# Mixture-of-experts encoder on one core: the expert loop written out, gather and scatter placed inside the neighbouring experts' chunk streams

### Which function is being tuned?

```python
def swiglu(a, w_gate, w_up, w_down):
    return (jax.nn.silu(a @ w_gate) * (a @ w_up)) @ w_down

def moe_swiglu(a, w_router, w_gate, w_up, w_down):
    logits = jnp.einsum('nd,de->ne', af, w_router)
    top_logits, top_idx = lax.top_k(logits, TOP_K)      # 2 of 8
    gates = jax.nn.softmax(top_logits, axis=-1)
    ...
    # every expert: its tokens through swiglu, times the gate, added to the tokens' rows
    out = jnp.zeros((n, d)).at[slot_tok].add(ys * slot_gate[:, None])
```

### What was edited?

The loop over experts becomes eight copies in a row, each with its two bodies under an `If`, whose conditions are all read once ahead of the first; the semaphore counts are constants, and the chunks have one running number. `RAW` goes from 6 to 5, `SPLIT` from 3 to 4, and ScalarE and VectorE split 3 chunks ahead (`LEAD`) where they split 2 ahead. TensorE gathers expert e+1 ahead of chunk 38 of expert e, and VectorE and ScalarE split the gathered rows after chunk 39's turn. TensorE scatters expert e-1 ahead of chunk 2 of expert e, and VectorE adds one quarter of it in each of the turns of chunks 2 to 5. The scatter's PSUM banks change. Of the post-norm gains two instead of three are held at once.

```diff
-SLOT, RAW, SPLIT = 2048, 6, 3
+SLOT, RAW, SPLIT = 2048, 5, 4
+LEAD = SPLIT - 1
...
-        SCATTER_BANK = (3, 5)
+        SCATTER_BANK = (7, 3)
+        LAST_SCATTER_BANK = (7, 5)
+        GATHER_AT = FFN_AT["d", NFC - 2, 0]
...
+        def chunk_hi(act, n):
+            if n >= len(chunks):
+                return
+            act.wait_ge(slot_in[n % RAW], 16 * (n // RAW + 1))
             if n >= SPLIT:
-                act.wait_ge(chunk_used, n - SPLIT + 1 + N_FFN * rounds)
+                act.wait_ge(chunk_used, n - SPLIT + 1)
...
# ScalarE
                 for j, (kind, c, half) in enumerate(FFN):
-                    chunk_hi(act, C_MOE + j + 2, r)
+                    if j:
+                        chunk_hi(act, n0 + j + LEAD)
...
                     if (kind, c, half) == ("d", NFC - 2, 1):
-                        hidden_hi(r, NFC - 1)
+                        hidden_hi(e, NFC - 1)
+                        if e < NE - 1:
+                            gathered_hi(e + 1)
...
                     copy(ysb[:, half * BANK:(half + 1) * BANK], bank(4 + half)).then_inc(moe_y_ok, 1)
+                chunk_hi(act, n0 + N_FFN + LEAD)
...
-            with act.Fori(0, NE) as e:
-                many = act.value_load(fulli[0:1, bass.ds(e, 1)], min_val=0, max_val=1)
-                with act.If(many > 0):
+            many = [act.value_load(fulli[0:1, e:e + 1], min_val=0, max_val=1) for e in range(NE)]
+            for e in range(NE):
+                with act.If(many[e] > 0):
                     full_expert(e)
-                with act.If(many < 1):
+                with act.If(many[e] < 1):
                     expert(e)
-                with act.If(e < NE - 1):
-                    gathered_hi(e + 1)
...
# VectorE
+            def add_rows(e, q, banks):
+                half, t = divmod(q, T)
+                dve.wait_ge(moe_scatter_mm, 4 * e + q + 1)
+                part = acc[:, t, half * BANK:(half + 1) * BANK]
+                dve.tensor_tensor(part, bank(banks[half] - t), part, ALU.add).then_inc(moe_added, 1)
...
                 for j, (kind, c, half) in enumerate(FFN):
-                    chunk_lo(dve, C_MOE + j + 2, r)
+                    if j:
+                        chunk_lo(dve, n0 + j + LEAD)
+                    if e and 2 <= j < 6:
+                        add_rows(e - 1, j - 2, SCATTER_BANK)
...
                     if (kind, c, half) == ("d", NFC - 2, 1):
-                        hidden_lo(r, NFC - 1)
-                with dve.If(r < NE - 1):
-                    gathered(r + 1)
...
+                        hidden_lo(e, NFC - 1)
+                        if e < NE - 1:
+                            gathered(e + 1)
+                chunk_lo(dve, n0 + N_FFN + LEAD)
...
# TensorE
                 for j, (kind, c, half) in enumerate(FFN):
+                    if e and j == 2:
+                        scatter(e - 1, SCATTER_BANK)
                     if (kind, half) == ("u", 0) and c:
-                        hidden_T(r, c - 1)
+                        hidden_T(e, c - 1)
+                    if j == GATHER_AT and e < NE - 1:
+                        gather(e + 1)
...
                     if (kind, c, half) == ("g", 1, 1):
-                        pe.wait_ge(moe_selT_ok, r + 1)
-                        pe.wait_ge(moe_added, r * 4 + 1)
+                        at_least(pe, moe_added, 4 * e)
                         for t in range(T):
                             q = pe.transpose(ps[:, 3, t * P:(t + 1) * P], selg[:, t, :], ident)
                         q.then_inc(moe_selT_tr, 1)
-                with pe.If(r < NE - 1):
-                    gather(r + 1)
...
             def full_expert(e):
...
+                if e:
+                    scatter(e - 1, SCATTER_BANK)
...
-                pe.wait_ge(moe_added, r * 4 + 3)
-                with pe.If(r < NE - 1):
-                    gather(r + 1)
+                pe.wait_ge(moe_full_added, T * (e + 1))
+                if e < NE - 1:
+                    gather(e + 1)
...
-            with pe.Fori(0, NE) as e:
-                many = pe.value_load(fulli[0:1, bass.ds(e, 1)], min_val=0, max_val=1)
+            many = [pe.value_load(fulli[0:1, e:e + 1], min_val=0, max_val=1) for e in range(NE)]
+            for e in range(NE):
```

More of the change, by code:

```diff
@@ L51 @@
 C_MOE = C_DOUT + N_DOUT
-assert N_FFN % RAW == 0 and N_FFN % SPLIT == 0
 Z_BANKS = ((0, 384), (384, 768), (768, ZW))
-JOBS = NE + 1
+C_PLE1 = C_MOE + 8 * N_FFN
 def ffn_order():
@@ L213, in hybrid_encoder @@
         x_in = [sem(f"x_in{t}") for t in range(T)]
-        gb_in = [sem(f"gb_in{i}") for i in range(3)]
+        gb_in = [sem(f"gb_in{i}") for i in range(2)]
         mask_in = sem("mask_in")
@@ L339, in hybrid_encoder, with load @@
         assert len(chunks) == C_MOE
-        def load(eng, n, source, tiles, width, rounds=0):
+        experts_w = [w.rearrange("a e (k p) n -> (a e) p k n", p=P) for w in (moe_w_gate, moe_w_up, moe_w_down)]
+        for e in range(NE):
+            for kind, c, half in FFN:
+                chunks.append(ffn_source(kind, c, half, *[w[e] for w in experts_w]))
+        assert len(chunks) == C_PLE1
+        chunks += ple_source(1)
+        def load(eng, n, source, tiles, width):
             if n >= RAW:
-                eng.wait_ge(split_ok, n - RAW + 1 + N_FFN * rounds)
+                eng.wait_ge(split_ok, n - RAW + 1)
             dst = raw[:, n % RAW, 0:tiles * width].rearrange("p (k n) -> p k n", k=tiles)
@@ L365, in chunk_lo, with chunk, expert_chunk, at_least @@
                               ALU.subtract).then_inc(split_ok, 1)
-        def chunk(pe, n, tiles, width, rounds=0):
-            pe.wait_ge(split_ok, n + 1 + N_FFN * rounds)
+        def chunk(pe, n, tiles, width):
+            pe.wait_ge(split_ok, n + 1)
             return [w[:, n % SPLIT, 0:tiles * width].rearrange("p (k n) -> p k n", k=tiles) for w in (whi, wlo)]
+        def expert_chunk(e):
+            return C_MOE + N_FFN * e
+        def at_least(eng, s, count):
+            if count > 0:
+                eng.wait_ge(s, count)
         class Ahead:
@@ L458, in _ @@
                 load(sp, n, source, tiles, width)
[L460 to L470, removed]
             for t in range(T):
@@ L659, in _ @@
             for s, step in enumerate(FFN):
-                ahead(C_FFN + s + 2)
-                ffn_step(C_FFN, s, *step, 0, 0)
+                ahead(C_FFN + s + LEAD)
+                ffn_step(C_FFN, s, *step, 0)
                 if step == ("d", NFC - 1, 0):
@@ L674, in _ @@
                 n = C_QKV + 2 * c + 1
-                ahead(n + 2)
+                ahead(n + LEAD)
                 for t in range(T):
@@ L701, in hidden_hi, with expert @@
                 upper(mhTh[:, c % 2, :], bank(2), moe_hidden_hi)
-            def expert(r):
+            def expert(e):
+                n0 = expert_chunk(e)
+                for s in (ffn_silu, ffn_hidden_hi):
+                    act.sem_inc(s, 2 * NFC)
                 for j, (kind, c, half) in enumerate(FFN):
-                    chunk_hi(act, C_MOE + j + 2, r)
+                    if j:
+                        chunk_hi(act, n0 + j + LEAD)
                     if (kind, half) == ("g", 1):
-                        used(act, C_MOE + j, r)
-                        act.wait_ge(moe_hidden, r * NFC + c + 1)
+                        used(act, n0 + j)
+                        at_least(act, moe_hidden, e * NFC + c)
@@ L724, in full_expert @@
-            def full_expert(r):
-                act.wait_ge(moe_rows_split, r * 2 + 3)
+                chunk_hi(act, n0 + N_FFN + LEAD)
+            def full_expert(e):
+                n0 = expert_chunk(e)
+                act.wait_ge(moe_rows_split, 2 * e + 2)
                 for s, step in enumerate(FFN):
-                    chunk_hi(act, C_MOE + s + 2, r)
-                    ffn_step(C_MOE, s, *step, r, r + 1)
+                    if s:
+                        chunk_hi(act, n0 + s + LEAD)
+                    ffn_step(n0, s, *step, e + 1)
@@ L748, in _ @@
             pre(5)
-            for i in range(2, N_PLE):
-                chunk_hi(act, C_MOE + i, NE)
+            for i in range(LEAD + 1, N_PLE):
+                chunk_hi(act, C_PLE1 + i)
             ple(1)
@@ L857, in ple @@
                 else:
-                    for i in range(2, N_PLE):
-                        chunk_lo(dve, C_MOE + i, NE)
+                    for i in range(LEAD + 1, N_PLE):
+                        chunk_lo(dve, C_PLE1 + i)
                 for t in range(T):
@@ L862, in ple, with ffn_step @@
                     dve.tensor_tensor(xn[:, t, :], pair(2 * t), xn[:, t, :], ALU.mult).then_inc(y_ok, 1)
-            def ffn_step(n0, s, kind, c, half, r, f0):
+            def ffn_step(n0, s, kind, c, half, f0):
                 if kind == "u" and half:
@@ L1000, in _ @@
                 g, kind = divmod(c, 3)
-                ahead(C_QKV + 2 * c + 3)
+                ahead(C_QKV + 2 * c + 1 + LEAD)
                 if kind < 2:
@@ L1047, in _ @@
```

(133 more changed lines are left out.)

196 lines of the change are left out of this document (91 added, 105 removed).

### What did one profiled run look like?

The page is one execution under the profiler, slowest core; times in us unless marked ns, Lnnn a source line. Parts: engine busy times, 40 slices in busy tenths (PEclk is TensorE's granted clock), DMA queues, the critical chain, the costliest instruction groups (busy, mean ns, idle before and its releaser), DMA issues.

```text
span 1872.4 us, 24125 instructions
## 1 busy us (share of the span) xinstructions
PE 1742.0 (93%) x9131; PEld 1473.4 (79%) x9132; DVE 1260.9 (67%) x1064; ACT 1038.1 (55%) x931; POOL 11.2 (1%) x21
## 2 busy tenths in 40 slices
PE   6698999997999799899899999997998999999996
PEld 6467999976877688688687999996887877877875
DVE  4745454466554688698688555455887886887875
ACT  4444433455444477577577443443775775766764
POOL 0000000000000000000000000000000000000000
PEclk9798999998999899999999999998999999999998
DMA  7304555545540299799699555555997997997970
GB/s 268 132 10 140 190 184 181 183 159 178 184 172 32 80 363 374 261 360 374 246 364 370 191 187 180 181 182 173 364 372 268 366 374 252 366 363 269 356 272 22
DMA packets 185103, 446.76 MB, mean 239 GB/s; under 512 B 7150, under 2 KB 7200, under 8 KB 184960
## 3 DMA queue, kind: packets, MB, share of 16 engines
q1 hardware_dynamic: 183472, 440.60, 65.6%
q0 software_dynamic: 1424, 4.50, 0.8%
q10 hardware_dynamic: 64, 0.02, 0.0%
HBM read 444.04 MB, written 1.05 MB: 238 GB/s over the span
## 4 chain that ended last, share of the span: by engine, by line
PE 86%; DVE 7%; issue 3%; ACT 3%; DMA 0%; DVEq 0%; ACTq 0%; SPq 0%
PE ps L1178 26%; PE ps L1180 26%; PE ps L1179 26%; PE ps L1164 5%; DVE wlo L364 1%; ACT whi L358 1%; PE ps L1449 1%; PE ps L1236 1%; DVE xn L799 1%; DVE h L801 1%; DVE arena L1076 0%; ACT fr_arena L508 0%; DVE fr_arena L767 0%; PE ps L1172 0%; DVE arena L1111 0%
## 5 line engine op out<-in xcount | busy, mean ns | idle before, releaser
L364 DVE TENSOR_TENSOR wlo<-raw,whi 128x2048 fp32r<-128x2048 f32 (+1 forms) x422 | 954.9, 2269 | 472.9 <-ACT whi L358 443.3
L358 ACT ACTIVATE whi<-raw 128x2048 fp32r<-128x2048 f32 (+1 forms) x422 | 800.2, 1898 | 502.5 <-PE ps L1180 465.4
L1178 PE MATMUL ps<-wlo,fr_arena 128*128 128x512 f32 (+1 forms) x1428 | 573.7, 402 | 47.7 <-DVE fr_arena L767 17.0
L1180 PE MATMUL ps<-whi,fr_arena 128*128 128x512 f32 (+1 forms) x1428 | 564.6, 395 | 0.0
L1179 PE MATMUL ps<-whi,fr_arena 128*128 128x512 f32 (+1 forms) x1428 | 563.6, 395 | 0.0
L1178 PEld LDWEIGHTS ps<-wlo,fr_arena 128*128 128x128 f32 x1428 | 271.7, 190 | 113.7 <-DVE wlo L364 33.9
L1180 PEld LDWEIGHTS ps<-whi,fr_arena 128*128 128x128 f32 x1428 | 271.8, 190 | 60.6
L1179 PEld LDWEIGHTS ps<-whi,fr_arena 128*128 128x128 f32 x1428 | 272.2, 191 | 57.3 <-issue 1.0
L1178 PE MATMUL ps<-xTl,whi 128*128 128x256 f32 x896 | 254.9, 284 | 2.4 <-DVE xTl L767 2.4
L1180 PE MATMUL ps<-xTh,wlo 128*128 128x256 f32 x896 | 254.5, 284 | 0.0
L1179 PE MATMUL ps<-xTh,whi 128*128 128x256 f32 x896 | 254.3, 284 | 0.0
(11 more groups left out here) (172 smaller groups left out, 923.0 us busy)
## 6 DMA issues: line engine op xcount, KB each, us to landing
raw<-in_moe_w_gate SPq DMA_DIRECT2D x112, 1024.0 KB, 5.8
raw<-in_moe_w_up SPq DMA_DIRECT2D x112, 1024.0 KB, 5.8
raw<-in_moe_w_down SPq DMA_DIRECT2D x112, 1024.0 KB, 5.1
raw<-in_dil_w_qkv SPq DMA_DIRECT2D x18, 1024.0 KB, 5.0
raw<-in_ffn_w_gate SPq DMA_DIRECT2D x14, 1024.0 KB, 5.1
raw<-in_ffn_w_up SPq DMA_DIRECT2D x14, 1024.0 KB, 5.0
raw<-in_ffn_w_down SPq DMA_DIRECT2D x14, 1024.0 KB, 4.8
raw<-in_ple_w_gate SPq DMA_DIRECT2D x8, 1024.0 KB, 5.0
```

Of the source, the lines that this page charges most:

```text
L358: act.activation(whi[:, n % SPLIT, 0:w], raw[:, n % RAW, 0:w], ACT.Copy).then_inc(whi_ok, 1)
L364: dve.tensor_tensor(wlo[:, n % SPLIT, 0:w], raw[:, n % RAW, 0:w], whi[:, n % SPLIT, 0:w].bitcast(F32), ALU.subtract).then_inc(split_ok, 1)
L1178: pe.matmul(out_, lh, rl, start=start, stop=False, skip_group_check=True)
L1180: return pe.matmul(out_, ll, rh, start=False, stop=stop, skip_group_check=True)
```

### What were the times without the change?

| what | value |
|---|---|
| three runs | 1877.82 us median (1871.63 to 1879.18) |
| span of the profiled execution | 1872.4 us |
| the profiled execution's own time | 1872.4 us by the profiler, between the runs' 1871.63 and 1877.82 us |
| TensorE matmul busy | 1742.0 us, 93% of the span |
| VectorE busy | 1260.9 us, 67% |
| ScalarE busy | 1038.1 us, 55% |
| the chain that ended last | TensorE 86%, VectorE 7%, issue 3%, ScalarE 3% |
| split of a chunk on ScalarE (`whi`), mean | 1898 ns |
| split of a chunk on VectorE (`wlo`), mean | 2269 ns |
| matmul of 128x512 in an expert, mean | 395 to 402 ns, starts 0.23 us apart at full clock |
| DMA in the middle of a narrow expert | 352 to 399 GB/s |

### Did it help?

New time over old: 1.013, so slower.

| | before | after |
|---|---|---|
| median of the runs | 1877.87 us (4 runs, 1871.63 to 1879.18) | 1899.93 us (4 runs, 1897.88 to 1901.54) |
| ratio, 95% interval | | 1.013 [1.011, 1.015] |
| span of the profiled execution | 1872.4 us | 1899.1 us |
| TensorE matmul busy | 1742.0 us, 93% | 1761.1 us, 93% |
| VectorE busy | 1260.9 us, 67% | 1263.2 us, 67% |

The change made the kernel slower by 1.3%, about 22 us between the medians. The forecast was 1865 us, with 1883 as its upper end.

The account below looks back on a forecast made before the run. TensorE was taken to bound the experts, losing time only at hand-overs; about 10 us there plus perhaps 5 at the full expert's end, less 2 to 3, made 12 to 13 us less: 1865 us, 8 in 10 between 1845 and 1883.

Parts of the forecast that it names:

- TensorE is the bound, and the turn of the loop costs a wait at each hand-over: Inside narrow experts TensorE waits for almost nothing; at a hand-over it waits 3.76 us for `wlo` while the loop turns.
- The row with the clock of 0.66: After the 3.76 us wait at a hand-over, the granted clock is 0.66 over 5 us, 1.7 us more lost.
- Three chunks split ahead carry TensorE over the turn: At five narrow-to-narrow hand-overs, a shorter turn should no longer reach TensorE: at most 5.5 us for each.
- The wait of 1.84 us for the last hidden block stays: TensorE's wait of 1.84 us for an expert's last hidden block was to stay.
- The last add lands about 3 us late: Behind chunk 5, transposes wait for VectorE's last add, which lands about 3 us after TensorE is there.
- a gain of 1 to 3 us at each of five hand-overs: At the narrow-to-narrow hand-overs, after the late adds, 1 to 3 us remain at each of five places, about 10 us.
- The strongest rival in the prediction: TensorE waits 5 us or more behind chunk 5, clock falls: about 1887 us; slower by over 0.5% had 0.18.
- The products are left as they are: The change leaves the products, gather and scatter (3.60 us) as they were.
- The full expert's end gives 5 us: Behind the full expert TensorE stands for 9.87 us; the change gives perhaps 5 us, about half of it.
- Eight condition reads and the uncovered scatter take back 2 to 3 us: Reads ahead of the first expert and the uncovered scatter at the full expert's head take back 2 to 3 us.

### Why was the prediction wrong?

The main cause of the measured outcome is a new wait that the change set up in six experts: the transposes behind chunk 5 wait 2.8 us for VectorE's adds of the expert before, and behind four of these six waits, in the profiled execution, TensorE's matmuls ran at half rate for a while. With the scatter in other PSUM banks, so that nothing needs the adds before chunk 8, the changed kernel took 1873.94 us in place of 1899.93, a ratio of 1.0008 to the kernel before in place of 1.013. The second cause is where `fr_arena` came to lie, the buffer with the experts' split rows and hidden blocks, which are the stationary operands of their matmuls: moved 64 bytes, the changed kernel took 1890.6 us. With both mended it took 1865.09 us (0.9951 [0.993, 0.9972]).

- **TensorE is the bound, and the turn of the loop costs a wait at each hand-over: right.** The wait of 3.76 us for `wlo` went; at most 0.95 us of it is left in the changed kernel, and one hand-over has a stop of 2.26 us of no named cause. The row with the clock of 0.66 that the prediction set behind the 3.76 us belongs to another hand-over, with 3.20 us of waiting at 1425 us; behind the 3.76 us the clock was 0.66 over 5 us as well.
- **Three chunks split ahead carry TensorE over the turn: not needed.** With 64 bytes of padding and the buffer counts of before put back, six raw slots and three split pairs, the changed kernel took 1889.19 us against 1890.6 with the padding alone. One wait for `wlo` of 2.33 us came up, the others stayed under 1 us. So what shortened the hand-overs lies in the rest of the change: the loop written out and the work moved off its end.
- **The wait of 1.84 us for the last hidden block stays: right** (1.85 to 1.87 us in all seven narrow experts). The sum took it as unchanged, but matmuls at half rate (0.43 us apart) followed it in six experts of seven, where it had been two of seven before; over the 5 us around one such wait the granted clock was 0.66. These are counts of one execution each.
- **The last add lands about 3 us late: right, it was 2.8. What it costs was mis-sized; this is the first step that failed.** The sum kept a gain of 1 to 3 us at each of five hand-overs, about 10 us in all, and had no fall of the clock behind the new wait. There are six places, since the expert behind the full one waits as well: 16.9 us of waiting. Behind four of them the clock fell, at up to 1.4 us more each (seven matmuls, 0.2 us each). That is some 22 us; the runs with other banks give 23 to 27 us. The gain of 10 us at the hand-overs was gone with it. The strongest rival in the prediction, at 1887 us, had the clock falling behind a wait of 5 us or more; 2.8 us was followed by a fall four times of six.
- **The products are left as they are: the second step that failed.** Their number is, their pace isn't: matmuls with the stationary operand in `fr_arena` start 0.2327 us apart in place of 0.2291. The kernel before, with `fr_arena` moved to its new place and nothing else changed, runs at 0.2327 too and takes 1888.83 us (1.0078 [1.0045, 1.0111]). By the count of 4284 such matmuls it is 15 us; the three comparisons by time (the 64 bytes alone, the 64 bytes with the other banks, and this one) give 7, 11 and 15. The Trainium skill (TensorE: Matmul & The Clock Gate, Step-by-step: what each phase is for) says that "Loading the next tile's weights doesn't steal SBUF read bandwidth from the running matmul." Here the loads are shorter than the distance of starts (190 and 192 ns), yet the pace follows the place of the operand that is loaded; by what, no run here shows, so the runs neither confirm that sentence nor refute it.
- **The full expert's end gives 5 us: mis-sized, and given back.** The wait of the first matmul there fell by 3.0 us (9.68 to 6.69; the 9.87 us in the prediction is that of the weight load). The next expert then scatters the zeros that stand for the full one (3.6 us) and waits 2.83 us for their adds.
- **Eight condition reads and the uncovered scatter take back 2 to 3 us: too little.** The first expert's start has 8.1 us more idle time, 7.23 and 3.99 us against 2.40 and 0.74. With each condition read at its expert that start was as before, but the kernel took 1905.57 us (1891.66 to 1912.98), and waits of 2.58 and 3.83 us stood at later hand-overs: nothing was gained. The Trainium skill (Runtime: NRT & Kernel Launch, Instruction fetch mechanics) says that a taken branch to a target outside the fetched window forces a DMA fetch before execution goes on. The stop of 3.99 us after two matmuls of the first expert, where the profile names nothing that was waited for, could be of that kind; no run here shows that it is.

That the mended kernel's 1865.09 us falls on the forecast time is partly luck: its start still costs what it costs in the changed kernel, which the forecast did not have in full.

What stays open: which property of the address matters. `fr_arena` ran at the faster pace at bytes 207168, 211264 and 203072 and at the slower at 211200, the only one of the four that is a multiple of 128; but `xTh`, another buffer of stationary operands and a multiple of 128 before and after, has 0.227 us. `arena` moved along each time. Why the clock fell behind some waits of 1.9 and of 2.8 us and not behind others is open too, as is what part of the start is reading and what part fetching code.

### What carries over to other kernels?

Work taken off a hand-over lands in someone's queue: before moving an accumulation into a stream, find what overwrites its source buffer next, and when the last piece is due on an engine whose every turn waits for the consumer. Here another pair of banks, free until chunk 8, was worth 23 us. And when a change to buffers moves other tiles, compare the pace of unchanged instructions in the two traces first; a pad that shifts a tile by a few bytes, or puts it in the old kernel where the new one has it, tells placement from program in one run.

### What did the runs show of the hardware that was not expected?

- Moving a stationary operand by 64 bytes changed the distance between 128x512 matmuls that use it from 0.2327 to 0.2291 us (1.6%); matmuls with operands elsewhere kept 0.227 (128x512) and 0.120 us (128x256).
- Waits of 1.85 to 2.8 us between long stretches of matmuls at full clock were followed by four to eight matmuls 0.43 us apart in the changed kernel's trace, but not each time: 104 matmuls ran at half rate in that trace, 47 with the 64 bytes and 46 with the 64 bytes and the other banks.
- The wait of 1.8 to 1.9 us for the last hidden block was followed by such a fall 19 times of 28 in the four traces with `fr_arena` at byte 211200 (six of seven in the changed kernel, four with the other banks, three with the conditions read one by one, six in the kernel before with `fr_arena` moved). In the four traces with it elsewhere it was 5 of 28 (two in the kernel before, none with the 64 bytes, two with the 64 bytes and the other banks, one with the buffer counts of before). Each is a single execution, and no run shows why.
- Executions of one kernel differ with the clock that they are granted: with the other banks the fastest of ten took 1870.05 us at a mean granted clock of 0.973, the slowest 1885.84 us at 0.963.
